# The last expert's second matrix in two column halves, its outputs handled by columns, and products of ones ahead of TensorE's last waits

**Profile.** The page is one execution under the profiler, slowest core; times in us unless marked ns, Lnnn a source line. Parts: engine busy times, 40 slices in busy tenths (PEclk is TensorE's granted clock), DMA queues, the critical chain, the costliest instruction groups (busy, mean ns, idle before and its releaser), DMA issues.

```text
span 799.6 us, 10198 instructions
## 1 busy us (share of the span) xinstructions
PE 739.1 (92%) x4195; PEld 445.9 (56%) x4195; DVE 233.6 (29%) x568; ACT 123.9 (15%) x246; POOL 15.1 (2%) x34
## 2 busy tenths in 40 slices
PE   7999999999999999999999999979977996899976
PEld 6869944588888884554444354443434443343432
DVE  3437399561204013562121121121111111111111
ACT  2333001133223110110110011110010110000011
POOL 1022000000000000000000000000000000000000
PEclk9999999999999999999999999999999999999996
DMA  9952244353232772539999999999999999999992
GB/s 324 386 203 93 104 150 165 125 196 108 105 110 102 293 338 105 211 146 412 419 427 427 428 426 428 428 427 428 425 428 428 426 429 427 425 429 429 427 426 106
DMA packets 37378, 246.26 MB, mean 308 GB/s; under 512 B 4135, under 2 KB 6356, under 8 KB 25046
## 3 DMA queue, kind: packets, MB, share of 16 engines
q1 hardware_dynamic: 35218, 245.47, 75.3%
q10 hardware_dynamic: 2116, 0.15, 0.2%
HBM read 244.56 MB, written 1.05 MB: 307 GB/s over the span
## 4 chain that ended last, share of the span: by engine, by line
PE 76%; DMA 19%; DVE 2%; ACT 2%; issue 1%; SPq 0%; DVEq 0%
PE ps L1248 18%; PE ps L1491 16%; DMA ring<-in_w_exp_in_dram 10%; PE ps L1260 9%; PE ps L1508 7%; PE ps L1272 5%; DMA ring<-in_w_exp_out_dram 4%; PE ps L1543 4%; DMA arena<-in_w_exp_in_dram 4%; PE ps L1469 4%; PE ps L1421 3%; PE ps L1291 2%; PE ps L1520 2%; PE ps L1532 1%; ACT arena L660 1%; DMA xs<-in_x_dram 1%
## 5 line engine op out<-in xcount | busy, mean ns | idle before, releaser
L1248 PE MATMUL ps<-hT,ring 128*128 128x256 f32 x640 | 142.6, 383 | 1.9 <-DVE hT L726 1.9
L1248 PEld LDWEIGHTS ps<-hT,ring 128*128 128x128 f32 x640 | 121.9, 192 | 19.3 <-DVE hT L726 2.1
L1491 PE MATMUL ps<-ring,arena 128*64 128x512 f32 x448 | 104.1, 613 | 5.0 <-DMA ring<-in_w_exp_in_dram 5.0
L1491 PEld LDWEIGHTS ps<-ring,arena 128*64 128x64 f32 x448 | 36.1, 135 | 68.7 <-issue 65.1
L1260 PE MATMUL ps<-ring,hT 128*128 128x512 f32 x160 | 69.2, 592 | 0.0
L1508 PE MATMUL ps<-ring,arena 128*64 128x512 f32 x224 | 51.2, 597 | 8.4 <-ACT arena L660 8.4
L1143 DVE TENSOR_TENSOR arena<-arena,ps 128x256 f32<-128x256 f32 x20 | 12.2, 610 | 144.0 <-ACT arena L653 144.0
L1469 PEld LDWEIGHTS ps<-arena 128*128 128x128 f32 x416 | 48.7, 196 | 8.8 <-issue 8.8
L1543 PE MATMUL ps<-arena 128*128 128x512 f32 x104 | 50.5, 630 | 1.0 <-DVE arena L1169 1.0
L1469 PE MATMUL ps<-arena 128*128 128x128 f32 x416 | 51.1, 282 | 0.0
L1260 PEld LDWEIGHTS ps<-ring,hT 128*128 128x128 f32 x160 | 30.2, 190 | 36.9 <-issue 36.8
(11 more groups left out here) (238 smaller groups left out, 590.7 us busy)
## 6 DMA issues: line engine op xcount, KB each, us to landing
ring<-in_w_exp_in_dram SPq DMA_DIRECT2D x42, 2048.0 KB, 36.7
arena<-in_w_exp_in_dram SPq DMA_DIRECT2D x22, 2048.0 KB, 34.8
ring<-in_w_exp_out_dram SPq DMA_DIRECT2D x21, 2048.0 KB, 34.9
ring<-in_w_in_dram SPq DMA_DIRECT2D x14, 2048.0 KB, 9.0
arena<-in_w_exp_out_dram SPq DMA_DIRECT2D x11, 2048.0 KB, 33.9
ring<-in_w_out_dram SPq DMA_DIRECT2D x2, 2048.0 KB, 8.4
ring<-in_w_in_dram SPq DMA_DIRECT2D x2, 1024.0 KB, 7.2
ring<-in_w_conv_o_dram SPq DMA_DIRECT2D x1, 2048.0 KB, 7.9
```

The lines of the kernel that those rows point to most:

```text
L1248: last = mm(o[:, c * S2:(c + 1) * S2], w[:, k, c * P:(c + 1) * P], hT[:, k, :], start=k == 0, stop=k == KD - 1)
L1491: last = mm(ps[f * CAP:(f + 1) * CAP, 6 + n % 2, :].rearrange("p (g q b) -> p g q b", g=2, b=2), xg[:, k, at_slot:at_slot + CAP], expert_c ...
```

**Starting point.**

| what | value |
|---|---|
| median of three runs | 797.78 us |
| profiled execution, its own time | 801.36 us |
| span of the profiled execution | 799.6 us |
| TensorE matmuls busy | 739.1 us (92%) |
| VectorE busy | 233.6 us (29%) |
| ScalarE busy | 123.9 us (15%) |
| chain that ended last | PE 76%, DMA 19%, DVE 2%, ACT 2% |
| load rate, second of 40 slices (mixer weights) | 386 GB/s |
| load rate, 21st and 22nd slice (expert weights) | 427 GB/s |

**Reference program.**

```python
def hierarchical_moe(h, w_coarse, b_coarse, w_fine, b_fine, w_exp_in, w_exp_out):
    t = h.reshape(-1, D)
    p_grp = jax.nn.softmax((t @ w_coarse + b_coarse).astype(jnp.float32), axis=-1)
    p_top, grp = lax.top_k(p_grp, 1)
    ...
    top_logit, local = lax.top_k(fine_sel, EXPERT_TOPK)
    w = jax.nn.softmax(top_logit, axis=-1) * p_top
    combine = ...                                  # (tokens, 32), two entries per token
    for e in range(N_EXPERTS):                     # 32
        gate, up = jnp.split(t @ w_exp_in[e], 2, axis=-1)        # 1024 x 1024
        y = y + combine[:, e:e + 1] * ((jax.nn.silu(gate) * up) @ w_exp_out[e])   # 512 x 1024
    return y

x = x + hierarchical_moe(rms_norm(x, ffn_norm_g[l]), ...)
```

**Change tried.** The last load (`w_exp_out` of expert 31) becomes two loads, columns 0 to 511 and 512 to 1023, with a semaphore each. `low_out` of that expert does the left columns first and then the right ones, with a wait and a semaphore for each half. The last scatter, the last copies and the stores go left columns first, for both tiles of tokens, then right; VectorE copies tile 0 and ScalarE tile 1. Five products of ones (128x128 by 128x128, into a bank whose contents are no longer needed) stand ahead of both waits for weights in `low_in` of experts 30 and 31, and ahead of both halves of the last `low_out`.

```diff
+    WAITS = 5
@@ loads
-            def load_part(e, g, part):
+            def load_part(e, g, part, last=False):
...
+                if last:
+                    sp.dma_start(to[:, :, 0:512], src[:, :, 0:512]).then_inc(s_last, 16)
+                    to, src = to[:, :, 512:1024], src[:, :, 512:1024]
+                sp.dma_start(to, src).then_inc(expert_sem(g, part)[0], 16)
...
-            for a in range(TT):
-                for c in range(2):
+            for c in range(2):
+                for a in range(TT):
                     sp.wait_ge(s_final[a][c], 1)
@@ ScalarE
-                for a in range(TT):
-                    act.wait_ge(s_scat, SCATTERS + 2 * a + 2)
-                    nc.scalar.activation(xs[:, a, 512:1024], result(a)[:, 512:1024], ACT.Copy).then_inc(s_final[a][1], 1)
+                act.wait_ge(s_scat, SCATTERS + 2)
+                nc.scalar.activation(xs[:, 1, 0:512], result(1)[:, 0:512], ACT.Copy).then_inc(s_final[1][0], 1)
+                act.wait_ge(s_scat, SCATTERS + 4)
+                nc.scalar.activation(xs[:, 1, 512:1024], result(1)[:, 512:1024], ACT.Copy).then_inc(s_final[1][1], 1)
@@ VectorE
-                        dve.wait_ge(s_out_used, n + 1)
+                        if n == E - 1:
+                            dve.wait_ge(s_left, 1)
+                        else:
+                            dve.wait_ge(s_out_used, n + 1)
...
-                for a in range(TT):
-                    dve.wait_ge(s_scat, SCATTERS + 2 * a + 1)
-                    v.tensor_copy(xs[:, a, 0:512], result(a)[:, 0:512]).then_inc(s_final[a][0], 1)
+                for c in range(2):
+                    dve.wait_ge(s_scat, SCATTERS + 2 * c + 1)
+                    v.tensor_copy(xs[:, 0, c * 512:(c + 1) * 512], result(0)[:, c * 512:(c + 1) * 512])\
+                        .then_inc(s_final[0][c], 1)
@@ TensorE
                         if k % CB == 0:
+                            if n >= E - 2:
+                                keep_busy(WAITS, 5)
                             expert_landed(n // GROUPS, n % GROUPS, (k // CB,))
...
                 def low_out(n):
                     pe.wait_ge(s_act2, n + 1)
-                    expert_landed(n // GROUPS, n % GROUPS, (2,))
-                    for f in range(FT):
-                        for c in range(QUAD):
...
+                    for cs in [(0, 1, 2, 3)] if n < E - 1 else [(0, 1), (2, 3)]:
+                        if n == E - 1:
+                            keep_busy(WAITS, 5)
+                        if 3 in cs:
+                            expert_landed(n // GROUPS, n % GROUPS, (2,))
+                        else:
+                            pe.wait_ge(s_last, 16)
+                        for f in range(FT):
+                            for c in cs:
...
+                        last.then_inc(s_out_used if 3 in cs else s_left, 1)
...
+                def last_scatter():
+
+                    for c, taken in enumerate((s_Yv, s_Ya)):
+                        pe.wait_ge(taken, E)
+                        for a in range(TT):
+                            scatter_half(a, c).then_inc(s_scat, 1)
```

More of the change, by code:

```diff
@@ L274, in hybrid_decoder_layer @@
         s_scat = sem("experts_added")
+        s_last = sem("last_left_columns_landed")
+        s_left = sem("last_left_columns_in_psum")
         s_final = [[sem(f"result_tile{a}_half{c}_ready") for c in range(2)] for a in range(TT)]
@@ L420, in load_part @@
                     src = w_exp_out[0][bass.ds(e, 1), :, :]
-                sp.dma_start(expert_rows(g, part), src.rearrange("a (p k) n -> p (a k) n", p=P))\
-                    .then_inc(expert_sem(g, part)[0], 16)
+                to, src = expert_rows(g, part), src.rearrange("a (p k) n -> p (a k) n", p=P)
+                if last:
+                    sp.dma_start(to[:, :, 0:512], src[:, :, 0:512]).then_inc(s_last, 16)
+                    to, src = to[:, :, 512:1024], src[:, :, 512:1024]
+                sp.dma_start(to, src).then_inc(expert_sem(g, part)[0], 16)
             sp.wait_ge(s_ao_ps, 2)
@@ L436, in _ @@
                     sp.wait_ge(s_in_used[part] if part < 2 else s_out_used, n - 2)
-                    load_part(expert, n % GROUPS, part)
-            for a in range(TT):
-                for c in range(2):
+                    load_part(expert, n % GROUPS, part, last=n == E - 1 and part == 2)
+            for c in range(2):
+                for a in range(TT):
                     sp.wait_ge(s_final[a][c], 1)
@@ L1528, in low_out, with scatter_half, scatter @@
                     pe.wait_ge(s_act2, n + 1)
-                    expert_landed(n // GROUPS, n % GROUPS, (2,))
-                    for f in range(FT):
-                        for c in range(QUAD):
[L1532 to L1537, removed]
+                    for cs in [(0, 1, 2, 3)] if n < E - 1 else [(0, 1), (2, 3)]:
[7 more added lines that the diff above has]
+                            for c in cs:
+                                last = mm(ps[c * LOW:(c + 1) * LOW, 6 + n % 2, 256:512],
+                                          e_actT[:, 2 * (n % 2), f * LOW:(f + 1) * LOW],
+                                          expert_rows(n % GROUPS, 2)[:, f, c * 256:(c + 1) * 256],
+                                          start=f == 0, stop=f == FT - 1)
+                        last.then_inc(s_out_used if 3 in cs else s_left, 1)
+                def scatter_half(a, c):
+                    return mm(result(a)[:, c * 512:(c + 1) * 512], wplaceT[:, a * P:(a + 1) * P], y_sb[:, c * 512:(c + 1) * 512],
+                              start=False, stop=False, skip_group_check=True)
+                def scatter(n_taken):
                     pe.wait_ge(s_Yv, n_taken)
@@ L1542, in scatter @@
                         for c in range(2):
[L1543 to L1548, removed]
+                            last = scatter_half(a, c)
+                    last.then_inc(s_scat, 1)
+                def last_scatter():
[3 more added lines that the diff above has]
+                            scatter_half(a, c).then_inc(s_scat, 1)
                 def turn_places(q):
@@ L1578, in _ @@
                         n += 1
-                scatter(E, final=True)
+                last_scatter()
             with pe.Else():
```

**After the run.** The kernel needs nearly the same time, 0.44% more.

| | before | after |
|---|---|---|
| median, six runs each | 798.38 us | 802.10 us |
| range | 796.95 to 799.95 us | 799.62 to 803.32 us |
| profiled execution, its own time | 801.36 us | 802.16 us |
| its span | 799.6 us | 800.4 us |

The ratio is 1.0044, with a 95% interval of 1.0027 to 1.0061: the changed kernel is about 3.5 us slower. The two spans differ by 0.8 us only. The profiled execution of before took longer (801.36 us) than any of its six timed runs; that of after lies at its median. So the two traces understate the difference, and this matters for everything read from the first trace of before.

A forecast was written before the change was run, and what follows sets the result against it. Weight loads bound the kernel until they run out and the tail decides; ones filling TensorE's waits at full clock end the span at 794.9 against 799.6 us, 4.7 us off. Forecast 793.8 us, range 791.3 to 798.2.

The forecast's parts named there:

- the clock would hold with the ones: Last expert's tail: products of ones fill TensorE's waits, so the clock most likely stays full; five cost 1.2 us.
- the scatter would follow the right products without a gap: End of last output: left half is evicted meanwhile, so the scatter starts at once and takes 3.6 us.
- the tail before loses much to the clock: Kernel before, granted clock 0.50: 32 input records take 3.01 against 1.93 us, eight scatter records 6.08 against 3.63 us.
- the 4.7 us of the sum: Whole tail: end at 794.9 us against 799.6, so 4.7 us off, part of which the clock may take back.
- the left products and the right ones would each take half of 1.9 us: Last expert's output products: each half of the columns takes half of 1.9 us, left done at 786.2, right at 788.3.
- two sets of ones lie on the path, at 1.2 us each: Last output: ones run ahead of left and right products, on the path, five costing 1.2 us at full clock.
- 3.0 us lie between the last copy's start and the end: Kernel's end: last copy and store take 3.0 us, as before, from 791.9 or 792.0 to 794.9 us.
- the small pieces may load 0.5 us slower, hidden behind the ones: Last matrix's two loads: pieces of 2 KB may load 0.5 us slower, which hides behind the ones.
- the split itself wins time: Last output in halves: left half is evicted while the right is worked on; no separate size was given.
- a scatter start of 788.3 us: Last expert: activations at 784.0, ones to 785.2, left products to 786.2, ones to 787.4, right products to 788.3 us.
- 794.9 us of span: End of the kernel after: scatter done at 791.9 or 792.0 us, then 3.0 us more, against 799.6 before.
- The other side that the prediction named: Tail with clock still falling: ones 2.4 us twice, products and scatter double, ending near 799.5 us; no separate chance given.

**Why the prediction was wrong.**

The main cause of the 0.44% is what the change put between the last expert's activations and the final scatter: five products of ones, a round of left products, five products of ones, a round of right products, 6.4 us in one row, where a second trace of the kernel before has 3.2 us. Taking away the two sets of ones there, and nothing else, brought the kernel back to the time of before (ratio 0.9997, 0.9986 to 1.0007); taking away only the set between the rounds did nearly that (1.0007, 0.9992 to 1.0022). With the matrix loaded in one piece again the path was as long (6.9 us) and the kernel slower than before (1.0018, 1.0003 to 1.0034).

The prediction was 793.8 us, with a range to 798.2; 802.1 us were measured, outside it and on the other side. Step by step:

- That the clock would hold with the ones: right. It was granted in full from the last input half through the scatter.
- That the scatter would follow the right products without a gap: right. It starts at 791.27 us, as they end.
- That the tail before loses much to the clock, priced from the one trace there was: this step failed. In that execution the clock was at half from 781.6 to 795.3 us and the scatter took 6.08 us. In a second trace of the same kernel the clock fell at 777.4 us and was full again from 784.2 us, before the output products, and the scatter took 3.71 us. From the landing of the last input half to the end that is 16.3 us in place of 18.7. The warning was at hand: the profiled execution took 801.36 us, more than each of the timed ones. The same ones added to the kernel before, with one set ahead of its output products and nothing else changed, kept the clock full through its whole tail and gave no gain: ratio 0.9998 (0.9977 to 1.0018), so at most 1.8 us were there to be won, against the 4.7 us of the sum.
- That the left products and the right ones would each take half of 1.9 us: this step failed. The products of a 32-wide expert write four groups of 32 PSUM partitions (four column groups of TensorE's array), and the four run side by side: 32 records, which are 16 products, in 1.93 us. A half of the columns uses two of the groups, and its 16 records take 1.92 us as well. So two rounds kept apart by ones cost twice; without ones between them they overlap, to 2.82 us together. The Trainium skill, TensorE: Matmul & The Clock Gate, section Part 3: Packing small matmuls — row/col tiling, says that products whose weights sit in distinct 32-wide tiles of the array overlap; this trace agrees, by 1.92 us for 16 records on two groups against 1.93 for 32 on four.
- That two sets of ones lie on the path, at 1.2 us each: right in kind, and a little small (1.4 and 1.3 us). The step was made, and its cost was set against a gain that a usual execution does not offer.
- That 3.0 us lie between the last copy's start and the end: this step failed by 2.4 us. From the end of the last copy to the end of the span are 4.8 us in place of 2.4. In the kernel after the bulk of the four stores is through at about 797.5 us, 1.9 us behind the last copy; eight pieces of 2 KB follow from 798.54 to about 799.5 us, behind a packet of 16 KB of the instruction queue that ends at 798.55. In the first trace of before the last such packet ended at 796.10 us, ahead of the last store, and nothing came behind the bulk. The seven other traces, one of the kernel before and six of the changed kernel and its variants, have their scatter at full clock, 4.1 to 4.8 us there, and a packet of the instruction queue that ends behind the last copy; in five of them the last eight pieces start within 0.02 us of its end. No run isolated it, so this link is read from traces alone, and that the packet holds the pieces back is argued from the times.
- That the small pieces may load 0.5 us slower, hidden behind the ones: no trace shows even that. The right half was there 5.0 us behind the last input half, the whole matrix 4.9 to 5.0 us (from first product to first product).
- That the split itself wins time: not seen. The changed kernel without any ones is level with before (0.9991, 0.9974 to 1.0009), with 2.9 us from activations to scatter against 3.2 us.

The terms add up to the span: a scatter start of 788.3 us was forecast and 791.3 came (0.9 us from a later landing and what follows it, 0.9 in each of the two rounds, 0.25 in the ones), and 2.4 us more in copy and stores; 794.9 us of span were forecast and 800.4 measured, 5.5 us more. In time the miss is 8.3 us (793.8 to 802.1); the other 2.8 us come from where the sum started: a saving worked out from a profiled execution of 801.36 us was taken off a median of 797.78 us. The other side that the prediction named, a clock that falls with the ones in place, did not occur; its own terms (activations at 784.0, 2.4 us of ones twice, 1.9 us of products twice, 6.1 to 7.2 us of scatter, 3.0 us) give 799.9 to 801.0 us, not 799.5.

How much of the 3.5 us the path explains: from the landing of the last input half to the end the kernel after takes 18.5 us, the second trace of before 16.3 us, so 2.2 us. That lies within what was measured for the kernel with the matrix in one piece (0.2 to 2.7 us slower than before) and at the lower edge of what was measured for the kernel after (2.2 to 4.9 us). The other 1.3 us stay open. The last input half landed 0.9 to 1.1 us later in the trace of after than in two of before, but that does not belong to the change: 0.8 to 1.0 us of it are there already at 544 us, long before the first changed load or product runs, and from there to the landing all eight traces of these kernels take 237.3 to 238.1 us.

**What to carry to other kernels.**

Before a tail is priced from a trace, put the profiled execution's own time beside the timed runs; where it stands above all of them, what looks like a standing cost, a half clock above all, may be that execution's alone, and a second trace is worth more than a finer sum. Filler products belong in front of waits that are surely longer than the filler: ahead of the input loads they cost nothing here, ahead of the output products they became the path. Splitting work along the dimension that is already spread over the array's column groups does not halve the time of a half; a split that keeps all four groups busy in both rounds would be another thing, and wasn't tried.

**What the runs showed of the hardware.**

- The clock of the same kernel falls at different moments. In two traces of before the half clock began at 781.6 and 777.4 us, each time in the products that followed an idle stretch of TensorE (2.76 and 3.07 us); the first lasted through most of the scatter, the second ended before the output products. The Trainium skill, TensorE: Matmul & The Clock Gate, section What's actually happening, says of the start of a kernel that the number of products at the low clock varies from run to run; these two traces show the like at a kernel's end.
- Two rounds of products on different column groups overlap when they follow each other directly: 2.82 us for both against 1.92 us for one. Behind a wait for the load they did not (3.89 us together, 1.92 of it behind the landing).
- The last store can land some 2 us behind the bulk of its data. In the kernel after the DMA engines move 283 to 381 GB/s from 795.5 to 797.5 us; a packet of 16 KB of the instruction queue then takes 1.0 us, and the last eight pieces of 2 KB behind it another 1.0 us. The store took 4.4 us from issue to landing, where one with no such packet behind its issue took 2.0 us.
